# Half of a depthwise convolution moved into the attention of a hybrid decoder block, tap blocks from memory, channel sums on GpSimd

## The edit

- The filler goes on behind `u_proj` with the first token half of the convolution (`conv_half(0)`); what the attention doesn't take of it runs behind it (`rest(fill)`). A filler may now give a time at which it wants to go on, instead of a matmul.
- The diagonal tap blocks come from the host (`cdiag`, 512 KB of float32 for each of eight channel groups) by DMA on GpSimd's queue; GpSimd doesn't build them any more.
- ScalarE takes the convolution and its square from PSUM; GpSimd adds both up over the eight channel groups in float32, and one float32 matmul each with a matrix of 1/1024 gives mean and mean square.
- The first half's LayerNorm is woven into the second half's matmuls, the second half's into the first half of `w_out`.
- The memory's tiles are normalised in the last context quarter, and its K and V follow the query projections.
- The copies of the GLU output (`h4`) and the two halves of a chunk of the selection map no longer wait for each other (`joins`).
- The second token half of the residual (`xr_load(1)`) is fetched after the first half of `w_out`; before, it was fetched ahead of it.

```diff
-BLOCK_ORDER = list(KV_COLS) + [f"q{i}" for i in range(4)] + ["w1k", "w1v"]
+BLOCK_ORDER = list(KV_COLS) + [f"q{i}" for i in range(4)] + ["mk0", "mk1", "mv0", "mv1", "w1k", "w1v"]
...
-    def dma(self, Q, out, in_, r=(), w=(), pw=(), owner=None, **kw):
-        self._waits(Q, r, w, pw)
+    def dma(self, Q, out, in_, r=(), w=(), pw=(), owner=None, joins=False, **kw):
...
+        if joins:
+            self._waits(Q, r, (), ())
+        else:
+            self._waits(Q, r, w, pw)
...
         def u_proj():
...
+                if j4 == 1:
+                    h4_tiles(1)
+                    h4_more(1)
             P1.close()
...
+            conv_tiles(0, 2)
+            h4_tiles(3)
+            h4_more(8)
+            yield from conv_half(0)
...
+        def settle(ready_=(), vac=()):
+            while need(ready_, vac) > PE.clk:
+                yield need(ready_, vac)
...
+        def dg_load(X, ch):
+            j = ch % len(X["dg"])
+            dma(POOL, X["dg"][j][:, :, :], self.cdiag_d[ch, :, :].rearrange("p (s n) -> p s n", s=32), w=[X["dgb"][j]])
+
+        def conv_half(tc):
...
+            for ch in range(8):
+                k = tc * 8 + ch
+                h4_more(8 * tc + 8)
+                b, j, dj = 6 + k % 2, k % 2, ch % len(dg)
+                hj, hb = h4_at[k]
+                yield from settle([dgb[dj], hb], [bankb[b]])
+                for st in range(8):
+                    for g in range(4):
+                        op(PE, lambda: nc.tensor.matmul(bank[b][32 * g:32 * g + 32, :], lhsT=dg[dj][:, 8 * g + st, :], rhs=hj[:, g, 4 * st:4 * st + 512], start=(st == 0), stop=(st == 7), skip_group_check=True), r=[dgb[dj], hb], w=[bankb[b]])
+                        yield True
...
+                op(ACT, lambda: nc.scalar.activation(out=cv[:, ch, :], in_=bank[b][:, :], func=AF.Identity, bias=cb, scale=0.5), r=[bankb[b], pvb], w=[cvb_[ch]])
...
+                op(ACT, lambda: nc.scalar.activation(out=sq, in_=bank[b][:, :], func=AF.Square, bias=cb, scale=0.5), r=[bankb[b], pvb], w=[sqb])
+                if ch:
...
+                    op(POOL, lambda: nc.gpsimd.tensor_tensor(out=acc[:, 0, :], in0=a0, in1=cv[:, ch, :], op=ALU.add), r=a0b + [cvb_[ch]], w=[accb[0]])
+                    op(POOL, lambda: nc.gpsimd.tensor_tensor(out=acc[:, 1, :], in0=acc[:, 1, :], in1=sq, op=ALU.add), r=[sqb], w=[accb[1]])
+
+        def conv_norm(tc, sb_):
...
+            for kind in range(2):
+                yield from settle([accb[kind]], [bankb[sb_[kind]]])
+                op(PE, lambda: nc.tensor.matmul(bank[sb_[kind]][:, :], lhsT=ones32[:, :], rhs=acc[:, kind, :], start=True, stop=True), r=[accb[kind], ones32b], w=[bankb[sb_[kind]]])
+                yield True
...
-                if t > PE.clk and next(filler, self) is not self:
-                    continue
+                if t > PE.clk:
+                    f_ = next(filler, 1e18)
+                    if f_ is True:
+                        continue
+                    if f_ < t:
+                        PE.clk = f_
+                        continue
...
-        for k in range(8):
-            conv_group(k)
...
-        for k in range(8, 16):
-            conv_group(k)
-            ln_chunk(0, k - 8)
...
+        xr_tile(0)
+        conv_tiles(1, 7)
+        h4_tiles(1)
...
+        rest(fill)
         xr_load(0)
...
+        side = conv_norm(0, (4, 5))
+        both(conv_half(1), side)
+        rest(side)
+        self.mark("w_out")
+        fill = conv_norm(1, (4, 5))
...
-            drain(w_out_block(cb, wt, wb, 0, rot_proj))
+            both(w_out_block(cb, wt, wb, 0, rot_proj), fill)
...
+        rest(fill)
+        HG.close()
+        xr_tile(1)
+        xr_load(1)
```

More of the change, by code:

```diff
@@ L28 @@
 PV_QN, PV_KNC, PV_KNS, PV_KNW, PV_MQN, PV_MKN = 64, 65, 66, 67, 68, 69
-PV_CB, PV_LNG, PV_LNB, PV_CW = 70, 78, 86, 94
-PV_GB = 94 + 256
+PV_CB, PV_LNG, PV_LNB = 70, 78, 86
+PV_GB = 94
 PV_POSK = PV_GB + 24
@@ L33 @@
 NPV = PV_POSV + 32
-CB_CS, CB_WS, CB_TRI, CB_CM, CB_OV, CB_ID, CB_ONE, CB_ID4 = 0, 128, 256, 384, 1408, 1441, 1569, 1697
-NCB = 1729
+CB_CS, CB_WS, CB_TRI, CB_CM, CB_OV, CB_ID, CB_ONE = 0, 128, 256, 384, 1408, 1441, 1569
+NCB = 1697
 CHUNK = [256] + [512] * 7
@@ L46 @@
 KV_COLS = {"kc": C_KC, "vc": C_VC, "ksl": C_KSL, "vsl": C_VSL, "kw": C_KW, "vw": C_VW}
-BLOCK_ORDER = list(KV_COLS) + [f"q{i}" for i in range(4)] + ["w1k", "w1v"]
+BLOCK_ORDER = list(KV_COLS) + [f"q{i}" for i in range(4)] + ["mk0", "mk1", "mv0", "mv1", "w1k", "w1v"]
 for _i in range(4):
     BLOCK_ORDER += [f"ua{_i}", f"ub{_i}"]
-BLOCK_ORDER += ["mk0", "mk1", "mv0", "mv1"] + [f"wo{i}" for i in range(8)] + ["mq0", "mq1", "wo1", "wo0", "mq0", "mq1", "mo0", "mo1"]
+BLOCK_ORDER += [f"wo{i}" for i in range(8)] + ["mq0", "mq1", "wo1", "wo0", "mq0", "mq1", "mo0", "mo1"]
 BLOCK_ORDER += ["gt0"]
@@ L329, in build @@
         self.pvec_d = dr("pvec", [128, NPV])
+        self.cdiag_d = dr("cdiag", [8, 128, 1024])
         self.cbf_d = dr("cbf", [128, NCB], BF16)
@@ L363, in build @@
         pvb = self.buf("pvec")
-        cid = self.tile(G, "cid", [128, 288], BF16)
+        cid = self.tile(G, "cid", [128, 256], BF16)
         cidb = self.buf("cid")
@@ L367, in build @@
         epsb = self.buf("eps")
+        ones32 = self.tile(G, "ones32", [128, 128], F32)
+        ones32b = self.buf("ones32")
+        MK = self.scope()
+        kmnT = self.tile(MK, "kmnT", [128, 4, 256], BF16, hi=True)
+        kmnTb = [self.buf(f"kmnT{h}") for h in range(4)]
+        vmaug = self.tile(MK, "vmaug", [128, 2, 4, NV], BF16, hi=True)
+        vmaugb = self.buf("vmaug")
         NX = 4
@@ L373, in xload @@
         def xload(gt):
-            return dma(SP, xt[gt % NX][:, :], self.xc[gt * 128:(gt + 1) * 128, :], w=[xtb[gt % NX]])
+            src = self.xc[gt * 128:(gt + 1) * 128, :] if gt < 16 else self.memb[(gt - 16) * 128:(gt - 15) * 128, :]
+            return dma(SP, xt[gt % NX][:, :], src, w=[xtb[gt % NX]])
         xtok = [xload(0)]
-        dma(SP, cid[:, :], self.cbf_d[:, CB_ID:CB_ID + 288], w=[cidb])
+        dma(SP, cid[:, :], self.cbf_d[:, CB_ID:CB_ID + 256], w=[cidb])
         xtok += [xload(1)]
@@ L382, in build @@
         op(DVE, lambda: nc.vector.memset(eps[:, 1:2], 1e-5), pw=[epsb])
+        op(DVE, lambda: nc.vector.memset(ones32[:, :], 1.0 / 1024), w=[ones32b])
         op(ACT, lambda: nc.scalar.activation(out=eps[:, 2:3], in_=eps[:, 0:1], func=AF.Ln), r=[epsb], pw=[epsb])
@@ L546, in build @@
         op(POOL, lambda: nc.gpsimd.memset(VaugW[:, :, :, 128:129], 1.0), w=Vaugb)
+        op(POOL, lambda: nc.gpsimd.memset(vmaug[:, :, :, 128:129], 1.0), w=[vmaugb])
         hT = self.tile(P1, "hT", [128, 16, 1056], BF16)
@@ L553, in build @@
         xs0b = [self.buf(f"xs{j}") for j in range(3)]
+        HM = self.scope()
+        hmT = self.tile(HM, "hmT", [128, 16, 256], BF16)
+        hmTb = self.buf("hmT")
         ss0 = [self.tile(S0, f"ss{j}", [128, 4], F32) for j in range(NX)]
@@ L561, in norm_a @@
                 SP.wait(list(wslotb[gt + 1].w.values())[0])
-            if gt + NX < 16:
+            if gt + NX < 18:
                 xtok.append(xload(gt + NX))
@@ L568, in norm_b @@
             q_, i_ = gt // 4, gt % 4
+            if gt >= 16:
+                norm_tile_b(PV_NMKV, hmT, 128 * i_, hmTb, xs0[gt % 3], xs0b[gt % 3])
+                return
             norm_tile_b(PV_NMIX, hT, 32 + (q_ % 2) * 512 + i_ * 128, hTb[q_ % 2], xs0[gt % 3], xs0b[gt % 3], tail=htailb if gt == 7 else None)
@@ L612, in build @@
         op(DVE, lambda: nc.vector.tensor_scalar(out=eps[:, 3:4], in0=pvec[:, PV_MQN:PV_MQN + 1], scalar1=DH ** -0.5, scalar2=None, op0=ALU.mult), r=[pvb], pw=[epsb])
-        op(DVE, lambda: nc.vector.tensor_scalar(out=pvec[:, PV_CW:PV_CW + 256], in0=pvec[:, PV_CW:PV_CW + 256], scalar1=0.5, scalar2=None, op0=ALU.mult), w=[pvb])
         norm_a(2)
@@ L626, in next_norm @@
                     fn(t)
-            elif step == 1 and q_ < 3 and k_ < 4:
+            elif step == 1 and k_ < (4 if q_ < 3 else 2):
                 norm_b(gt)
-                if gt + 1 < 16:
+                if gt + 1 < 18:
                     norm_a(gt + 1)
@@ L646, in build @@
         HG = self.scope()
-        hglu = self.tile(HG, "hglu", [128, 8, 1056], BF16)
+        hglu = self.tile(CT, "hglu", [128, 8, 1056], BF16)
         hglub = [self.buf(f"hglu{c}") for c in range(8)]
@@ L682, in build @@
             wrel()
+        for blk in range(2):
+            wt, wb = wget()
+            for cc in range(2):
+                h = blk * 2 + cc
+                psi = proj_fm(wt, wb, cc, hmT, [hmTb], 0, 256)
+                pnorm(psi, 256, pvec[:, PV_MKN:PV_MKN + 1], [pvb], kmnT[:, h, :], kmnTb[h])
+            wrel()
+        for blk in range(2):
+            wt, wb = wget()
+            for mt in range(2):
+                psi = proj_tm(wt, wb, hmT, [hmTb], mt * 128, 256)
+                src = bank[psi][:, 0:256].rearrange("p (g d) -> p g d", g=2)
```

(214 more changed lines are left out.)

## The program it belongs to

```python
h = rms_norm(x, norm_mix)
q, kc, vc, ksl, vsl, kw, vw, g, u = split(h @ w_in)
o_cmp, p_cmp = compressed_attention(q, k_cmp, v_cmp)   # 8 heads, 2 groups
sel_idx = select_blocks(p_cmp)                         # top 16 blocks of 64
o_slc = selected_attention(q, ksl, vsl, sel_idx)
o_win = window_attention(q, kw, vw)
a, b = split(u)                                        # 1024 channels each
c = causal_depthwise_conv(a * sigmoid(b), conv_w, 31) + conv_b
o_conv = silu(layer_norm(c, ln_g, ln_b))               # over 1024 channels
x = x + concat(gated(o_cmp, o_slc, o_win), o_conv) @ w_out
x = x + memory_cross_attention(rms_norm(x), rms_norm(mem))
x = x + swiglu(rms_norm(x))
```

## The kernel as it stood

| what | value |
|---|---|
| time, median of 3 | 1809.27 us (1807.27 to 1811.74) |
| profiled execution: time / span of its slowest core | 1806.82 us / 1805.6 us |
| busy: TensorE / VectorE / ScalarE / GpSimd | 1645.7 / 1040.7 / 559.0 / 102.7 us |
| chain that ended last | PE 80%, DMA 8%, DVE 5%, ACT 4%, issue 3% |
| weight block (arena<-wblk), 1024 KB written | x106, 10.8 us from issue to landing |
| input rows (arena<-xc), 1024 KB | x24, 13.8 us |
| selection map (arena<-sel), 256 KB | x28, 3.9 us |

### Profiler output for the unedited kernel

One profiled execution on the slowest core, in us unless ns is written; L12 is line 12 of the kernel. 1 busy time (PEld: TensorE's weight loads), 2 busy tenths in 40 slices (PEclk: granted clock), 3 DMA queues, 4 the chain that ended last, 5 costly groups with the idle time before them and its releaser, 6 DMA issues.

```text
span 1805.6 us, 29841 instructions; the slowest of 8 cores (1796.3 to 1805.6 us)
## 1 busy us (share of the span) xinstructions
PE 1645.7 (91%) x10375; PEld 907.5 (50%) x10542; DVE 1040.7 (58%) x1966; ACT 559.0 (31%) x961; POOL 102.7 (6%) x150
## 2 busy tenths in 40 slices
PE   4899998999996657999679899999999999999998
PEld 2566545666663325877334344444444444444443
DVE  3543123566675455243545667677676777767776
ACT  2533244778776635033434010101001010010100
POOL 0000000000001141000000000000000000000000
PEclk9999998999998888999899999999999999999999
DMA  9910844313125447626523563745436464464614
GB/s 209 265 58 2 140 71 78 76 40 66 44 43 118 120 101 166 162 48 115 85 36 59 82 101 63 117 69 96 79 62 109 68 104 70 70 101 70 103 31 187
DMA packets 40400, 166.16 MB, mean 92 GB/s; under 512 B 6208, under 2 KB 22208, under 8 KB 22336
## 3 DMA queue, kind: packets, MB, share of 16 engines
q0 software_dynamic: 17616, 111.32, 37.5%
q1 hardware_dynamic: 22640, 52.93, 9.5%
HBM read 258.18 MB, written 8.52 MB: 148 GB/s over the span
## 4 chain that ended last, share of the span: by engine, by line
PE 80%; DMA 8%; DVE 5%; ACT 4%; issue 3%; SPq 0%; POOL 0%; DVEq 0%; ACTq 0%; POOLq 0%
PE pair L1491 15%; PE bank L1491 11%; PE bank L1543 8%; PE pair L1543 8%; PE bank L521 4%; PE pair L521 4%; PE bank L1246 4%; DMA arena<-sel 3%; PE pair L850 3%; PE bank L698 2%; DMA arena<-wblk 2%; PE bank L703 2%; PE bank L829 2%; DMA arena<-xc 2%; PE pair L1299 1%
## 5 line engine op out<-in xcount | busy, mean ns | idle before, releaser
L1491 PE MATMUL pair<-arena 128*128 128x512 bf16 x1253 | 287.4, 379 | 1.4
L839 ACT ACTIVATE arena<-bank,arena 128x512 bf16<-128x512 f32 (+3 forms) x402 | 214.9, 574 | 75.8 <-PE pair L850 31.3
L1491 PE MATMUL bank<-arena 128*128 128x512 bf16 x937 | 218.7, 379 | 1.2
L1491 PEld LDWEIGHTS pair<-arena 128*128 128x128 bf16 x1280 | 125.2, 98 | 151.0
L1510 ACT COPY arena<-pair 128x512 f32<-128x512 f32 x40 | 23.4, 586 | 515.1 <-PE pair L1491 503.5
L1543 PE MATMUL bank<-arena 128*128 128x512 bf16 x691 | 167.0, 382 | 7.6 <-DVE arena L1546 5.6
L1543 PE MATMUL pair<-arena 128*128 128x512 bf16 x694 | 165.4, 379 | 0.5
L1491 PEld LDWEIGHTS bank<-arena 128*128 128x128 bf16 x960 | 93.9, 98 | 113.3
L850 PE MATMUL pair<-arena 128*128 128x129 bf16 (+1 forms) x1184 | 123.4, 224 | 19.0 <-DVE arena L843 15.7
L1546 DVE TENSOR_TENSOR arena<-bank,arena 128x512 f32<-128x512 f32 x176 | 121.7, 692 | 31.5 <-PE bank L1543 31.5
L1546 DVE TENSOR_TENSOR arena<-pair,arena 128x512 f32<-128x512 f32 x176 | 121.7, 692 | 29.9 <-PE pair L1543 29.9
(11 more groups left out here) (194 smaller groups left out, 2013.6 us busy)
## 6 DMA issues: line engine op xcount, KB each, us to landing
arena<-wblk POOLq DMA_DIRECT2D x106, 1024.0 KB, 10.8
arena<-xc SPq DMA_DIRECT2D x24, 1024.0 KB, 13.8
arena<-arena SPq DMA_DIRECT2D x64, 135.0 KB, 2.5
y<-arena SPq DMA_DIRECT2D x8, 1024.0 KB, 3.8
arena<-sel SPq DMA_DIRECT2D x28, 256.0 KB, 3.9
arena<-memb SPq DMA_DIRECT2D x2, 1024.0 KB, 6.1
arena<-cbf SPq DMA_DIRECT2D x1, 360.2 KB, 26.7
arena<-pvec SPq DMA_DIRECT2D x1, 219.0 KB, 10.8
```

What stands on the lines that cost most here:

```text
L839: op(ACT, lambda: nc.scalar.activation(out=Pt[pj][:, c:e], in_=bank[si][:, c:e], func=AF.Exp, bias=biasT[:, bc:bc + 1]), r=[bankb[si], bia ...
L1491: op(PE, lambda: nc.tensor.matmul(bank[bi][:, :], lhsT=lhs[:, k, :], rhs=rhs[:, k, :], start=(fresh and k == 0), stop=(k == 7), skip_group ...
```

## Forecast, written ahead of the run

TensorE carries 80% of the chain of waits but waits from last selection to output projection. Those 177 us become 18 (memory K/V), 68 (attention's rest and leftover) and 35 (second half), 121: gain 56, less 6, giving 1759 us (1736 to 1787).

## On the chip

The kernel now needs 0.95% more time.

| | before | after |
|---|---|---|
| time, median of 6 | 1808.48 us | 1825.53 us |
| ratio after / before, 95% interval | | 1.0095 (1.0074 to 1.0115) |
| span of the slowest core in the profile | 1805.6 us | 1822.2 us |
| busy: TensorE / GpSimd | 1645.7 / 102.7 us | 1663.5 / 113.4 us |

The change made the kernel slower by about 17 us, just under 1%. Ratios, and the times of the experiments, are of executions in which no die ran at a lower clock than the other.

A forecast was written before the change was run, and what follows sets the result against it.

The forecast's parts named there:

- the term for fetching the tap blocks: Convolution's second half, 20 us alone: eight tap blocks take some 22 us alone, 35 with the residual beside them.
- The rival that was named: Filler's waits stall TensorE's queue in the attention, GpSimd's sums hold up weight loads: about 1825 us; chance of slower 0.04.
- The filling itself: Attention's idle time takes part of the convolution's first half, 20 us; 10 us added for what is left behind.
- The span: From the selection map's landings at 542.7 us to the output projection at 719.9: 177 us to be replaced.
- Memory K/V beside the query projections: Memory K/V beside dense matmuls: 4 times 3.5 us and about 4 for norms and transposes, 18 us.
- The landings of the selection map: Before the last head group's selected branch, five landings from 542.7 to 565.8 us; attention's rest, 70 us, loses about 12.
- its 45: Between attention and output projection: 10 us for the first half's leftover and 35 for the second half with its fetches.
- The residual's second half: Fetched only after the first half of the output projection; 6 us of the gain given back for it.

## Review

### Why the prediction was wrong

The forecast was 1759 us, a gain of 50; measured was a loss of 17. The main cause is the wait for the diagonal tap blocks that now come by DMA: TensorE stood still for 47.8 us in three waits for them, and a kernel in which two blocks, fetched ahead, serve all groups (the other fourteen are left out) took 1772.1 to 1775.0 us (0.9815 of the kernel before). The difference of that ratio to the changed kernel's 1.0095 is about 50 us: three quarters of the miss of 66.

- **The step that failed** is the term for fetching the tap blocks. The prediction charged it to the second half alone, 35 us where the matmuls take 20, and charged the first half's blocks nothing: it let their fetch run unseen beside the attention. But GpSimd ran its queue in order. The fetch stood behind GpSimd's multiplications that wait for the selection map, which ended a wait of 64.7 us at 573.0 us; it was issued at 575.6 and its block landed 18.6 us later. The gated input had ended at 561.6.
- **Why the attention stood still too.** The program that orders the instructions reckons a transfer as landed 3 us after its issue, so it put the convolution's matmuls into TensorE's queue ahead of the attention's. The attention's next matmul started at 595.0 us, behind the convolution's first at 594.4. With only the first two blocks fetched earlier, the attention's last transposes start at 634.5 us instead of 658.0, and the kernel took 1788.5 and 1788.9 us.
- **The ring of two.** Behind the attention TensorE waited 18.4 and 4.7 us more for blocks that are asked for only when a group has ended, and whose fetches ran beside those of seven blocks of the second half and 24 copies of the gated input. The Trainium skill's page "DMA: Bandwidth & Descriptors" (section "Issuing engines are not separate DMA queues") says that transfers run on the same 16 engines whichever engine starts them, and interleave. The trace agrees: with the transfer engines' busy share at 1.00 (660 to 680 us) a tap block took 15.3 us from issue to landing, at 0.85 (682.9 to 688.4 us) 5.5.
- **The rival that was named**, "the filler's waits, modelled rather than measured, stall TensorE's queue inside the attention", came about; it had 1825 us and a chance of 0.04 for slower. That it also hit the time is luck: only 24.7 of the 47.8 us lay inside the attention, and its other half, that weight loads are held up behind GpSimd's sums, is not seen: in the stretch from 550 to 760 us no wait of TensorE ends with a weight block.
- **The filling itself gained nothing**, even without the stall. The prediction let the attention take in part of the first half's 20 us at no cost and left 10 us behind it, since the program charges a convolution matmul 213 ns. In the kernel with two blocks for all, 150 of the 256 matmuls went in, each with about 225 ns of TensorE's modelled busy time (32 in one piece took 1.84 us before). The attention's rest, from the gated input's last matmul to the last transposes, took 71.9 us there; it took 69.3 before, and 57.7 with the first half run behind the attention. So the filling lengthened the attention by 14 us, about what it saved behind it. An estimate from the runs says the same of the whole: the kernel with the first half behind the attention took 1796.8 to 1799.6 us with 23.0 us of waits for tap blocks, about 1775 without them, and the kernel that fills took 1772.1 to 1775.0. Putting in four side by side at a time (204 matmuls, 20.5 us) gave 1769.6 and 1771.7 us, with a new wait of 5.8 us for copies of the gated input, so what the dearer form costs by itself is open.
- **The span was 12 us too long.** The prediction let the output projection start at 719.9 us, where the chain of waits meets it, but 64 of its matmuls ran before, from 708.1 us on. So 11.8 us of the span that the prediction set its terms against did not belong to the work that was changed (start us, us; L1246 is the output projection's matmul):

```profile
708.09 3.66 PE L1246 MATMUL bank<-arena 128*128 128x256 bf16 x32
711.58 3.66 PE L1246 MATMUL pair<-arena 128*128 128x256 bf16 x32
719.91 3.40 PE L1246 MATMUL bank<-arena 128*128 128x256 bf16 x16 [4.68 <-DVE arena L1249]
```

- **The other terms.** Memory K/V beside the query projections was priced at 18 us; the gated input starts 25.0 us later (22.2 with the two blocks for all), 9.3 of it a new wait for a weight block that the sum did not have. The landings of the selection map shrank as foreseen, from 23.1 us to 12.6 (560.2 to 572.8), and with no convolution in it the attention's rest is 11.6 us shorter, where the prediction had 12. From the attention's last transposes to the output projection's first matmul 96.7 us became 67.1, and 43.3 in the kernel with two blocks for all. The prediction had 45, and that this agrees is luck: its 45 held 15 for fetching blocks, and that kernel fetches none there, but waits 11.3 us for ScalarE to empty banks and 5.0 for GpSimd's sums, which the prediction left out. The sums by TensorE, which are gone, had made it wait 28.7 us for ScalarE before. The residual's second half, fetched later, cost nothing: from the output projection to the first matmul of the SwiGLU's seven-product blocks lie 331.4 us before and 331.0 after; 6 had been given back for it.

The stretches of the changed kernel add up: 25.0 later at the gated input, 5.8 won in it, 27.4 lost to the attention's end, 29.6 won to the output projection and 0.4 behind it make the 16.6 us by which the SwiGLU's seven-product blocks start later.

### What to carry to other kernels

Before work is put into another stage as a filler, follow each of its operands back to the queue that issues its fetch, and look what stands ahead of it there: here the queue passed the longest wait ahead of the fetch on to the filler, and the filler passed it on to the stage that it was meant to fill. Fetch a filler's first operands before that wait, and make the ring deep enough for a landing measured under load. If the order comes from a model, give the model that landing: here a filler emitted too early cost more (1825.5 us) than one that ran behind the stage (1796.8 to 1799.6). And compare what the filler adds to its host stage with what it saves behind it: here the two were about equal.

### What the runs showed of the hardware that was not expected

- A tap block of 256 KB in SBUF landed 4.8 to 20.2 us after its issue in one and the same kernel (that with two early blocks). In the changed kernel it was 18.6 and 15.3 us with the transfer engines' busy share at 1.0 or more meanwhile, and 5.5 at 0.85; what else sets it was not tested.
- Matmuls of 128x32 blocks cost 57 ns each in a row of 32 on the four column groups (1.84 us), about 100 ns (20.5 us for 204) when put in between other matmuls four side by side, and about 225 ns (33.7 us for 150) when put in one at a time. The last two are modelled busy times that overlap those of the neighbours.
- While the attention waited, from 580 to 600 us, the granted clock was 0.50, the lower of its two levels (1.2 of 2.4 GHz); with TensorE busy for 59 of 60 us from 560 to 620 us in the kernel with two blocks it stayed at 1.00.
